# A layer of DeltaNet, attention and SwiGLU: where scores, gain rows and operand sums stand in the engines' orders

## The chip, the cores and the metric

The kernel runs on one core of a Trainium2 chip. The metric is the device time of one execution in microseconds, the median over several runs. TensorE is called PE, VectorE DVE, ScalarE ACT, GpSimd POOL and SyncE SP. Each engine works off its own list of instructions in order, and the lists meet only at semaphores.

## The reference, cut to what matters

One layer is applied to 128 context tokens and 512 latent tokens with the same weights (width 1024):

```python
sh1, sc1, g1, sh2, sc2, g2 = adaln(c, w_ada[i], b_ada[i])
h = modulate(xs, norm1_g[i], sh1, sc1)
qkv, z, bl, al, na, gt = split_in(h, w_in[i])
o_dn, _ = deltanet_branch(qkv, z, bl, al, dn_conv[i], dn_a_log[i], dn_dt_bias[i],
                          dn_norm_g[i], state_dn[:, i])
q, k, v = na_qkv(na, na_qnorm_g[i], na_knorm_g[i])
o_na = na_latent(q, k, v, cache_na_k[:, i], cache_na_v[:, i], na_rpb[i])
xs = xs + g1[:, None] * merge(o_dn, o_na, gt, w_pa[i], w_pb[i], w_out[i])
xs = xs + g2[:, None] * swiglu(modulate(xs, norm2_g[i], sh2, sc2), ffn_w1[i], ffn_w3[i], ffn_w2[i])
...
def swiglu(h, w1, w3, w2):
    return (jax.nn.silu(h @ w1) * (h @ w3)) @ w2
```

`na_latent` is an attention of 8 heads of width 64 in which a latent query reads a window of its neighbours and all context keys, with one softmax over both.

## The kernel before, in words

The 640 tokens lie along the free axis in two halves of 320 (`HALVES`), and the channels along the partitions. Most float32 products are made as three faster ones of a "big" and a "small" part (`_r` names), so that each 128 x 128 tile of weights costs six matmuls of 320 columns. A small part is a subtraction on DVE, a big part a copy on ACT.

**Opening.** While the first channels of the normed input are projected to q and k (`opening_mm`, line 1302) and to the logits of beta and the decay (`logits_mm`, lines 1318 and 1320), PE also makes the rows of shift and scale (`ada_group`, line 1276, eight blocks of a group of 512 columns each, their weights fresh from HBM in the tiles `tri`, `WAH` and `wa_last`). `ada_select(n)` (line 1295) turns such rows into columns. From these DVE makes gain and shift (lines 2669 to 2674), then the modulated channels (2681) and their small part (2687). q of channels 2p and 2p+1 needs the columns of group p. In the loop over p a group is made whole in front of the two q products, and the selection stands behind them.

**Attention** (20 steps, one for each pair of heads and each tile of 128 queries; keys of 0, 2 or 3 neighbour tiles and one tile of context). In step j the list of PE holds, in this order: shared block 4j, `scores(j + 1)` (lines 1691 and 1693), shared block 4j+1, `turn_P` of the first head of step j-1 (the transposes of line 1736), a small piece for the next pair, `turn_P` of the second head, shared block 4j+2, `values(j - 1)` (the products of P and v, line 1750), shared block 4j+3. The shared blocks (lines 1634 and 1641) are a different matrix product, `w_pa`, which fills PE while DVE and ACT make the softmax: seven rows of output in eight blocks each, at the slots in `PA_AT`. A row's last block is always slot 4(3n-1), the first of a step, and the first block of the next row is the slot behind it. All rows use PSUM banks 6 and 7, one for each half, and DVE empties them (`pa_evict`, line 3053) between two rows. Of every three steps two have the second block and all have the first and third; the fourth is there in the first step alone.

In step j DVE's list holds `-max` of both heads of step j (line 3083, which also adds the bias and copies the scores out of PSUM), `pa_evict` where a row ends, then `1/sum` and `P` of both heads of step j-1 (lines 3089 and 3092), then pieces for the next pair. ACT's holds both `exp` (line 2371) and both copies `PT` of the transposes (line 2378). `-max` waits for the scores and, since `Sx` has four buffers, for `turn_P` of two steps earlier.

**SwiGLU.** The products are of Strassen's kind: seven products (`P1` to `P7` with the operands A11, S1, S2, A12, S3, S4, A22; `product`, line 1896) for each turn. Sums and small parts of operands are made ahead on DVE (`plain_small`, line 3189; `sum_small`, 3200; `split_of_h`, 3282; `sum_down`, 3294; `hid_small`, 3300; `sum_up`, 3307; `hidden`, 3314 and 3318), big parts on ACT (2452, 2510). The lists `act_ff_steps` and `dve_ff_steps` give their order by hand; `AT_LAST`, `AT_MIDDLE` and `AT_FIRST` put some of them at given turns. In the last round POOL makes the sums S1 to S4 of the weights (`sums_of_weights`, line 3560 and on), each of which waits only for its tile to be free and its weights to be loaded. `result` (line 3331) adds a product in PSUM to the output.

Of the kernel before, what the change touches and what calls it, by code (L numbers as in the profile page):

```python
# [14 lines left out]
P = 128  # L15
# [219 lines left out]
def pe_na_steps():  # L235
    names = ["sums q 0", "sums k 0", "sums c 0", "turn c 0", "turn v 0", "scores 0", "turn k 0"]
    for j in range(PAIRS_OF_HEADS + 1):
        names += [f"scores {j + 1}"] if j + 1 < PAIRS_OF_HEADS else []
        names += [f"turn P {2 * j - 2}"] if j else []
        names += named(PE_FIRST, j)  # L240
        names += [f"turn P {2 * j - 1}", f"PV {j - 1}"] if j else []
        names += named(PE_SECOND, j)
    return names

# [50 lines left out]
def even(n):  # L295

    return place_of(n) % 2 == 0
# [33 lines left out]
    return TURNS[n - 1][0] == "up" and n > FIRST  # L331


AT_LAST = {3: ("B11 0", "D1 0"), 4: ("D2 1", "D3 1", "B22 1"), 5: ("B21 1", "D4 1")}
AT_MIDDLE = {3: ("sum D1 0",), 4: ("sum D2 1", "sum D3 1", "sum D4 1")}
AT_FIRST = {4: ("B11 0", "D1 0"), 5: ("D2 1", "D3 1", "B22 1"), 6: ("B21 1", "D4 1")}


C22_SOON = (4, 6)
# [36 lines left out]

def dve_ff_steps():
    names = ["up 0 0", "A21 1", "up 0 1", "A22 1", "A11 1", "A12 1", "t gate", "t up", "A11 2", "A21 2", "sum T1", "sum T3", "sum T2", "sum T4"]
    names += ["hid 0", "T1", "A12 2", "A22 2", "T2", "hid 1", "A11 3", "T3", "S1 3", "S2 3", "hid 2", "A12 3", "S3 3", "T4", "S4 3", "A22 3", "sum D1 2"]
    soon, late = [], ["B11 2", "D1 2"]  # L380
    for n in range(FIRST, LAST + 1):
        more = [f"{o} {n + 1}" for o in OPERANDS] if n < LAST else []
        w = dict(zip(OPERANDS, more))
        if TURNS[n][0] == "up":
            sums = [f"sum S1 {n + 1}", f"sum S2 {n + 1}"]
            ahead = [*sums, *late] if n == FIRST else [*late, *AT_FIRST.get(n, ()), *sums]
            sums_done = [f"C22 {n}", f"C11 {n}", w["S1"]] if n in C22_SOON else [f"C11 {n}", w["S1"], f"C22 {n}"]
            names += [*soon, w["A11"], *ahead, *sums_done, f"sum S3 {n + 1}", w["A12"], *AT_MIDDLE.get(n, ()), f"C12 {n}", f"sum S4 {n + 1}", f"hid1 {n}"]
            if even(n):
                names += [w["S2"], f"hid {n}", f"sum D1 {n}", w["S3"], w["S4"], w["A22"]]  # L390
                soon, late = [], [f"B11 {n}", f"D1 {n}"]
            elif TURNS[n + 1][0] == "up":
                names += [f"sum D2 {n}", f"sum D3 {n}", w["S2"], f"hid {n}", f"D2 {n}", f"sum D4 {n}", w["S3"], w["S4"], w["A22"]]
                soon, late = [f"D3 {n}", f"B22 {n}"], [f"B21 {n}", f"D4 {n}"]
            else:
                names += [f"sum D2 {n}", f"sum D3 {n}", f"hid {n}"]
                soon, late = [], []
            continue
# [21 lines left out]
def build(nc, A):  # L420
    top = ExitStack()
    with top:
# [824 lines left out]
        def _(e):  # L1247
# [79 lines left out]
            ada_select(0)  # L1327
            e.wait_ge(vec_out, 1)
            e.wait_ge(rstd_done, 1)
            for p in range(4):  # L1330
                if p == 0:
                    ada_group(1, range(0, KD // 2))
                elif p < 3:
                    ada_group(p + 1)
                for k in (2 * p, 2 * p + 1):
                    e.wait_ge(h_done, k + 1)
                    opening_mm("q", k)
                    if k == 0:
                        ada_group(1, range(KD // 2, KD))
                if p < 3:  # L1340
                    ada_select(p + 1)
                for k in (2 * p, 2 * p + 1):
                    opening_mm("k", k)
                for k in (2 * p, 2 * p + 1):
                    logits_mm(k)
            e.wait_ge(raw["q"], 1)
            for k in range(KD):
                opening_mm("v", k)
# [325 lines left out]
            def shared(slot):  # L1674
                if slot in PA_AT:
                    pa_block(*PA_AT[slot])
# [107 lines left out]

            for j in range(PAIRS_OF_HEADS):
                shared(4 * j)
                if j + 1 < PAIRS_OF_HEADS:
                    scores(j + 1)
                shared(4 * j + 1)
                if j:  # L1790
                    turn_P(2 * j - 2)
                for_next_pair(PE_FIRST, j)
                if j:
                    turn_P(2 * j - 1)
                shared(4 * j + 2)
                if j:
                    values(j - 1)
                shared(4 * j + 3)
                for_next_pair(PE_SECOND, j)
# [831 lines left out]
        def _(e):  # L2631
# [712 lines left out]
            wait(dve_ff, "sum T2")  # L3344
            sum_of_h(4, x21, t_small[:, 1, :, :])
            first_hidden()
            split_of_h(1)
            plain_small(2, "A12")
            plain_small(2, "A22")
            split_of_h(2)  # L3350
            plain_hidden(1)
            plain_small(3, "A11")
# [10 lines left out]
            for n in range(FIRST, LAST + 1):  # L3363
                if n in UPS:
# [27 lines left out]
                    sum_up("C12", n)  # L3392
                    weight_sum(n + 1, "S4")
                    hidden(1, n)
                    if even(n):
                        sum_small(n + 1, "S2")
                        hidden(0, n)
# [75 lines left out]
        def _(e):  # L3473
# [74 lines left out]
            def sums_of_weights(p):  # L3548
# [6 lines left out]
                def free(o):  # L3555
                    if slot_free(p, o):
                        wait(pe_ff, slot_free(p, o))

                free("S1")
                pool_ff.done(e.tensor_tensor(s1, a21, a22, ALU.add), f"S1 {p}")  # L3560
                free("S2")
                wait(pool_ff, f"S1 {p}")
# [32 lines left out]
```

## Time and profile before

| what | value |
|---|---|
| median of 3 runs | 1319.24 us (1318.65 to 1321.17) |
| the profiled execution | 1319.04 us, of which span 1317.2 us |
| PE busy | 1293.6 us (98%) |
| DVE busy | 970.1 us (74%) |
| ACT busy | 699.8 us (53%) |
| POOL busy | 171.2 us (13%) |
| mean granted clock of PE | 0.997 |

The profiled execution is 1.84 us longer than its span, and 0.2 us below the median. By stretches: PE is busy for 36.46 of the first 50 us, for 112.41 of the 113 us of attention (692 to 805 us), and for 391.84 of the 399.20 us of SwiGLU behind 918 us. A row of the timeline gives the start, the time from the first start to the last end, the engine, the line, the tiles and shapes, and behind "x" how many like instructions it holds; the ends of matmuls are modelled, so that rows of PE overlap, and the pace is read from one start to the next.

### The profile page before, as it was taken

The page shows a single profiled execution, that of the slowest core. Times are in us where ns is not written, and L with a number is a line of the kernel's source. Part 1 is how long each engine was busy: PE and PEld are TensorE (multiplying, and loading weights), DVE is VectorE, ACT ScalarE, POOL GpSimd, SP SyncE. Part 2 cuts the span into 40 slices and gives each one's busy share as a digit, 9 for nine tenths or more (in the row PEclk, how much of TensorE's full clock was granted, in tenths as well). Part 3 has the DMA queues.
Part 4 walks back from the last instruction along what each step waited for, and adds up shares of the span by engine and source line. Part 5 has one row for each costly group of instructions (what it writes and reads, how often), then busy time and mean ns, then how long its engine had stood idle before and what let it go on. Part 6 is the DMA issues. An engine that isn't in the chain of part 4 may idle for free.

```text
span 1317.2 us, 25979 instructions
## 1 busy us (share of the span) xinstructions
PE 1293.6 (98%) x9834; PEld 1217.2 (92%) x9834; DVE 970.1 (74%) x2230; ACT 699.8 (53%) x1578; POOL 171.2 (13%) x161
## 2 busy tenths in 40 slices
PE   6999999999999999999999999999999999999998
PEld 4898999999999999999988889999999999999998
DVE  6676867777685867767446666767999688987995
ACT  4464736465464646455365654437564355534643
POOL 1002020202002020200202220000103300041022
PEclk8999999999999999999999999999999999999999
DMA  9743533333143333324425215522223323233223
GB/s 317 233 129 96 163 103 117 113 98 117 50 139 96 115 101 102 92 64 146 139 82 178 80 57 175 157 61 56 82 80 97 89 72 97 65 97 97 77 61 105
DMA packets 207860, 144.59 MB, mean 110 GB/s; under 512 B 9471, under 2 KB 197159, under 8 KB 207607
## 3 DMA queue, kind: packets, MB, share of 16 engines
q1 hardware_dynamic: 207447, 142.79, 36.6%
q8 instruction: 79, 1.29, 0.4%
q14 instruction: 46, 0.38, 0.1%
q10 hardware_dynamic: 288, 0.13, 0.0%
HBM read 126.73 MB, written 17.99 MB: 110 GB/s over the span
## 4 chain that ended last, share of the span: by engine, by line
PE 87%; DVE 5%; ACT 2%; SPq 2%; issue 2%; DMA 1%; DVEq 0%; ACTq 0%
PE ps L1302 31%; PE ps L1896 25%; PE ps L1641 7%; PE ps L1556 3%; PE ps L1496 2%; PE ps L1563 2%; PE ps L1276 1%; PE ps L1575 1%; PE ps L1750 1%; PE ps L1388 1%; PE ps L1634 1%; PE ps L1782 1%; SPq L921 1%; PE ps L1574 1%; PE ps L1736 1%
## 5 line engine op out<-in xcount | busy, mean ns | idle before, releaser
L1302 PE MATMUL ps<-hT_r,WAH_r 128*128 128x320 f32 x624 | 154.6, 329 | 0.0
L1302 PE MATMUL ps<-xT_r,WAH_r 128*128 128x320 f32 x624 | 142.0, 309 | 0.0
L1896 PE MATMUL ps<-d_part_r,W_r 128*128 128x320 f32 x660 | 136.8, 310 | 1.1 <-DVE xT L3331 0.7
L1302 PE MATMUL ps<-hT_r,W_r 128*128 128x320 f32 x592 | 133.6, 308 | 0.0
L1896 PEld LDWEIGHTS ps<-d_part_r,W_r 128*128 128x128 f32 x660 | 107.5, 188 | 2.2 <-DVE xT L3331 1.5
L1302 PEld LDWEIGHTS ps<-hT_r,WAH_r 128*128 128x128 f32 x624 | 100.4, 189 | 9.7 <-issue 8.8
L1896 PE MATMUL ps<-t_big_r,W_r 128*128 128x320 f32 x380 | 107.5, 310 | 1.0 <-ACT naT L2510 0.5
L1302 PEld LDWEIGHTS ps<-xT_r,WAH_r 128*128 128x128 f32 x624 | 104.5, 188 | 0.0
L1896 PE MATMUL ps<-b_part,W_r 128*128 128x320 f32 x456 | 101.2, 309 | 0.0
L1302 PEld LDWEIGHTS ps<-hT_r,W_r 128*128 128x128 f32 x592 | 98.7, 188 | 0.1
L1896 PE MATMUL ps<-t_small_r,W_r 128*128 128x320 f32 x304 | 93.9, 309 | 0.0
L1302 PE MATMUL ps<-hT_r,naT_r 128*128 128x320 f32 x400 | 91.7, 310 | 0.3 <-DVE xT_r L2687 0.3
L3506 POOL TENSOR_TENSOR gm<-sqkq,dt 128x1280 f32<-128x1280 f32 x8 | 23.5, 2940 | 509.9 <-DVE Xc L2900 509.9
L1896 PEld LDWEIGHTS ps<-b_part,W_r 128*128 128x128 f32 x456 | 76.2, 188 | 0.0
L3560 POOL TENSOR_TENSOR oT<-oT 128x512 f32<-128x512 f32 (+1 forms) x12 | 19.0, 1585 | 411.4 <-PE ps L1896 280.7
L1302 PE MATMUL ps<-hT_r,WH_more 128*128 128x320 f32 x288 | 71.2, 328 | 0.6 <-DVE P6c L2891 0.5
L1302 PEld LDWEIGHTS ps<-hT_r,naT_r 128*128 128x128 f32 x400 | 66.8, 188 | 4.8 <-DVE xT_r L2687 4.0
L1896 PEld LDWEIGHTS ps<-t_big_r,W_r 128*128 128x128 f32 x380 | 69.0, 188 | 2.2 <-ACT naT L2510 1.2
L3331 DVE SCALAR_TENSOR_TENSOR xT<-ps,mods,xT 128x192 f32<-128x192 f32 (+2 forms) x132 | 51.0, 423 | 19.6 <-PE ps L1896 19.1
L1302 PE MATMUL ps<-xT_r,WH_more 128*128 128x320 f32 x288 | 65.3, 308 | 0.0
L2452 ACT ACTIVATE W_r<-oT 128x512 fp32r<-128x512 f32 (+1 forms) x101 | 61.0, 607 | 7.4 <-PE ps L1896 7.3
L1896 PEld LDWEIGHTS ps<-t_small_r,W_r 128*128 128x128 f32 x304 | 57.1, 188 | 0.0
(477 smaller groups left out, 3443.3 us busy)
## 6 DMA issues: line engine op xcount, KB each, us to landing
oT<-in_ffn_w SPq DMA_DIRECT2D x44, 512.0 KB, 5.1
W<-in_w_in SPq DMA_DIRECT2D x36, 512.0 KB, 4.6
WAH<-in_w_ada SPq DMA_DIRECT2D x16, 1024.0 KB, 6.1
naT<-in_w_in SPq DMA_DIRECT2D x24, 512.0 KB, 4.0
ext_dram<-naT SPq DMA_DIRECT2D x28, 320.0 KB, 3.9
oT<-in_ffn_w SPq DMA_DIRECT2D x32, 256.0 KB, 3.8
tA<-ext_dram SPq DMA_DIRECT2D x16, 320.0 KB, 4.0
GCB<-gc_dram SPq DMA_DIRECT2D x7, 640.0 KB, 4.5
```

The costliest lines, as they stand in the source:

```text
L921: e.dma_start(WP[i][:, 4 * j:4 * j + 4, kind * PAIR:(kind + 1) * PAIR], src).then_inc(ld_wp[i][j], 16)
L1276: m = e.matmul(ps[32 * j:32 * j + 32, bank, 0:n], csT[:, k, :], w[:, k, :], start=k < 4, stop=k >= 4, skip_group_check=True)
L1302: m = e.matmul(ps[:, bank + b, 0:n], w[:, k, :], x[:, k, a:a + n], start=k == 0 and i == 0, stop=k == KD - 1 and i == 2, skip_group_check= ...
L1496: m = e.matmul(ps[g:g + 32, 5, r:r + P], one[:, u, :], other[:, u, :], start=True, stop=True, skip_group_check=True)
L1556: m = e.matmul(ps[:, 2 + d, w * P:(w + 1) * P], kq[:, tile[d], w, :], S[:, d, :], start=True, stop=True, skip_group_check=True)
L1563: m = e.matmul(ps[:, (4, 6)[d], 0:P], XT[:, u, :], rr[:, d, :] if s else vrow[:, CT, :], start=True, stop=True)
L1641: m = e.matmul(ps[:, bank + b, 0:n], w[:, k, :], x[:, k, a:a + n], start=k == 0 and i == 0, stop=k == k_n - 1 and i == 2, skip_group_check ...
L1896: m = e.matmul(ps[:, bank, 0:HT], w[i][:, k, :], x[i][:, k, :], start=start and k == 0 and j == 0, stop=k == half - 1 and j == 2, skip_gro ...
L2452: act_ff.done(e.activation(w_big[i][:, 0:tiles_half(p), :], raw_half(p, s, j), ACT.Copy), f"{o} {p}")
L3331: m = e.scalar_tensor_tensor(x, ps[:, bank, a - half * HT:a - half * HT + w], mods[:, 2 * g + s + 40, c:c + 1], x, ALU.mult, ALU.add)
L3506: pool_dn.done(e.tensor_tensor(typed(AT[:, :, :]), kqs[:, :, 1, :].unsqueeze(1).to_broadcast([P, 2, NT, P]), typed(dtm[:, :, :]), ALU.mult ...
L3560: pool_ff.done(e.tensor_tensor(s1, a21, a22, ALU.add), f"S1 {p}")
```

## The change

It has six parts. In attention `scores(j + 1)` goes from behind the first shared block of step j to behind the third, directly in front of `values(j - 1)`. In the opening the groups of rows are made in halves between the q products, and the selections stand earlier. In SwiGLU: the small parts A12 and A22 of turn 2 go in front of the split T1 on DVE; the sums D2, D3, D4 of tile 1 go from in front of `C12 4` to behind `hid1 4` (`AT_HIDDEN`); the big and small parts of D2, D3, D4 and B21, B22 of tile 1 trade turns; and the four sums on POOL for the second turn of the last round wait for the last small part of the hidden rows (`D4`).

```diff
-AT_LAST = {3: ("B11 0", "D1 0"), 4: ("D2 1", "D3 1", "B22 1"), 5: ("B21 1", "D4 1")}
-AT_MIDDLE = {3: ("sum D1 0",), 4: ("sum D2 1", "sum D3 1", "sum D4 1")}
-AT_FIRST = {4: ("B11 0", "D1 0"), 5: ("D2 1", "D3 1", "B22 1"), 6: ("B21 1", "D4 1")}
+AT_LAST = {3: ("B11 0", "D1 0"), 4: ("B21 1", "B22 1"), 5: ("D2 1", "D3 1", "D4 1")}
+AT_MIDDLE = {3: ("sum D1 0",)}
+AT_HIDDEN = {4: ("sum D2 1", "sum D3 1", "sum D4 1")}
+AT_FIRST = {4: ("B11 0", "D1 0"), 5: ("B21 1", "B22 1"), 6: ("D2 1", "D3 1", "D4 1")}
...
+            ada_group(1, first)
+            blocks("q", 0)
+            ada_group(1, second)
+            blocks("q", 1)
+            ada_select(1)
+            blocks("k", 0, 1)
+            blocks("logits", 0, 1)
+            ada_group(2, first)
+            blocks("q", 2, 3)
+            ada_group(2, second)
+            blocks("k", 2)
+            ada_select(2)
+            blocks("k", 3)
+            blocks("logits", 2, 3)
+            ada_group(3)
+            blocks("q", 4)
+            ada_select(3)
+            blocks("q", 5)
+            blocks("k", 4, 5)
+            blocks("logits", 4, 5)
+            blocks("q", 6, 7)
...
                 shared(4 * j)
-                if j + 1 < PAIRS_OF_HEADS:
-                    scores(j + 1)
                 shared(4 * j + 1)
...
                 shared(4 * j + 2)
+                if j + 1 < PAIRS_OF_HEADS:
+                    scores(j + 1)
                 if j:
                     values(j - 1)
...
-            split_of_h(1)
             plain_small(2, "A12")
             plain_small(2, "A22")
+            split_of_h(1)
...
                     hidden(1, n)
+                    for name in AT_HIDDEN.get(n, ()):
+                        _, d, u = name.split()
+                        sum_down(int(u), d)
...
                 free("S1")
+                if TURNS[p] == ("down", (len(ROUNDS) - 1, 1)):
+                    wait(dve_ff, f"D4 {p - 2}")
                 pool_ff.done(e.tensor_tensor(s1, a21, a22, ALU.add), f"S1 {p}")
```

The lines of the changed kernel are higher than those of the kernel before: 1276 is 1278 there, 1295 is 1297, 1302 is 1304; 1634 is 1655, 1641 is 1662, 1691 and 1693 are 1712 and 1714, 1714 is 1735, 1736 is 1757, 1750 is 1771.

On PE, in attention, the end of step 1 of the kernel before (scores: 1691 and 1693; `turn_P`: 1736; `values`: 1750; a small piece: 1714; shared blocks: 1641):

```order
L1691 MATMUL ps<-WAH 128x384 x2
L1693 MATMUL ps<-ckT,WAH 128x128 x2
L1641 MATMUL ps<-xT_r,pa_big 128x320 x2
L1641 MATMUL ps<-oT_r,pa_big 128x320 x2
L1641 MATMUL ps<-xT_r,W_r 128x320 x2
L1736 MATMUL ps<-sq_c,Sx 128x128 x3
L1714 MATMUL ps<-sqn,sq_c 128x512
L1736 MATMUL ps<-sq_c,Sx 128x128 x3
...
L1641 MATMUL ps<-xT_r,W_r 128x320 x2
L1750 MATMUL ps<-PT,vrow_n 64x128 x6
```

The same end of step 1 in the changed kernel:

```order
L1757 MATMUL ps<-sq_c,Sx 128x128 x3
L1735 MATMUL ps<-sqn,sq_c 128x512
L1757 MATMUL ps<-sq_c,Sx 128x128 x3
L1662 MATMUL ps<-xT_r,pa_big 128x320 x2
L1662 MATMUL ps<-oT_r,pa_big 128x320 x2
L1662 MATMUL ps<-xT_r,W_r 128x320 x2
L1712 MATMUL ps<-WAH 128x384 x2
L1714 MATMUL ps<-ckT,WAH 128x128 x2
L1771 MATMUL ps<-PT,vrow_n 64x128 x6
```

The scores stood in front of a shared block and now stand between a shared block and the products of P and v.

On PE, in attention, the start of step 2 of the kernel before, where a row's last block (the halves apart) ends:

```order
L1634 MATMUL ps<-xT_r,pa_big 128x320
L1634 MATMUL ps<-oT_r,pa_big 128x320
L1634 MATMUL ps<-xT_r,W_r 128x320
L1691 MATMUL ps<-WAH 128x256 x2
L1693 MATMUL ps<-ckT,WAH 128x128 x2
L1634 MATMUL ps<-xT_r,pa_big 128x320
```

and in the changed kernel:

```order
L1655 MATMUL ps<-xT_r,pa_big 128x320
L1655 MATMUL ps<-oT_r,pa_big 128x320
L1655 MATMUL ps<-xT_r,W_r 128x320
L1655 MATMUL ps<-xT_r,pa_big 128x320
L1655 MATMUL ps<-oT_r,pa_big 128x320
L1655 MATMUL ps<-xT_r,W_r 128x320
...
L1757 MATMUL ps<-sq_c,Sx 128x128 x4
```

The next row's first block, which had the scores in front of it, now follows the last block of the row before at once.

On PE, in the opening, from group 2 of the rows (tile `WAH`) to the selection (line 1295) and the k products (from `oT_r`) of the kernel before:

```order
L1276 MATMUL ps<-WAH,csT 32x512 x8
L1302 MATMUL ps<-hT_r,naT_r 128x320 x2
L1302 MATMUL ps<-xT_r,naT_r 128x320 x2
L1302 MATMUL ps<-hT_r,W_r 128x320 x2
...
L1295 MATMUL ps<-sq_c,sqx 128x128 x4
L1302 MATMUL ps<-hT_r,oT_r 128x320 x2
```

and of the changed kernel:

```order
L1278 MATMUL ps<-WAH,csT 32x512 x4
L1304 MATMUL ps<-hT_r,naT_r 128x320 x2
L1304 MATMUL ps<-xT_r,naT_r 128x320 x2
L1304 MATMUL ps<-hT_r,W_r 128x320 x2
...
L1278 MATMUL ps<-WAH,csT 32x512 x4
L1304 MATMUL ps<-hT_r,oT_r 128x320 x2
L1304 MATMUL ps<-xT_r,oT_r 128x320 x2
L1304 MATMUL ps<-hT_r,W_r 128x320 x2
L1297 MATMUL ps<-sq_c,sqx 128x128 x4
```

The second half of the group went behind the two q products, and the selection behind one k product.

## Rows read from the trace of the kernel before

**Rows 1.** Waits of PE: releaser, us in total, times, longest us.

```profile
PE ps L1896 <- DVE xT L3331: 0.7, 1, 0.7
PE ps L1896 <- ACT naT L2510: 0.5, 1, 0.5
PE ps L1896 <- DVE naT L3307: 0.5, 1, 0.5
PE ps L1896 <- DVE d_part_r L3300: 0.3, 1, 0.3
```

**Rows 2.** Timeline of PE, opening: start us, us, engine, line, operation [idle before <- releaser].

```profile
32.35 1.07 PE L1276 MATMUL ps<-WAH,csT 128*32 128x512 f32 x8
34.66 1.07 PE L1276 MATMUL ps<-WAH,csT 128*32 128x512 f32 x8 [1.24 <-DMA WAH<-in_w_ada]
...
40.97 1.92 PE L1276 MATMUL ps<-wa_last,csT 128*32 128x512 f32 x16
...
44.69 0.60 PE L1295 MATMUL ps<-sq_c,sqx 128*128 128x128 f32 x4
...
48.50 0.56 PE L1302 MATMUL ps<-hT_r,naT_r 128*128 128x320 f32 x2 [0.29 <-DVE xT_r L2687]
```

**Rows 3.** The tile wa_last: its transfers and their time from issue to landing.

```profile
L921 SPq DMA_DIRECT2D wa_last<-in_w_ada x4: 729/1418/1420, 28.1 to 31.8; - x4
DMA to landing us min/median/max: 7.9/8.7/8.8
```

**Rows 4.** Timeline of PE, attention, the end of one step and the start of the next.

```profile
720.01 0.45 PE L1641 MATMUL ps<-xT_r,W_r 128*128 128x320 f32 x2
720.39 0.88 PE L1750 MATMUL ps<-PT,vrow_n 128*64 128x128 f32 x12
721.20 0.42 PE L1634 MATMUL ps<-xT_r,pa_big 128*128 128x320 f32 x1
...
721.60 0.30 PE L1634 MATMUL ps<-xT_r,W_r 128*128 128x320 f32 x1
...
722.03 0.30 PE L1634 MATMUL ps<-xT_r,W_r 128*128 128x320 f32 x1
722.26 0.92 PE L1691 MATMUL ps<-WAH 64*128 64x384 f32 x4
723.01 0.39 PE L1693 MATMUL ps<-ckT,WAH 64*128 64x128 f32 x4
723.33 0.41 PE L1634 MATMUL ps<-xT_r,pa_big 128*128 128x320 f32 x1
```

**Rows 5.** Timeline of DVE, attention, the same step and the next.

```profile
722.02 0.89 DVE L3053 SCALAR_TENSOR_TENSOR hT<-tA,ps 128x320 f32<-128x320 f32 x2 [0.34 <-PE ps L1634]
...
724.76 0.69 DVE L3083 CUSTOM_DVE_ANT_0 Sx<-ps,tri 128x512 f32<-128x512 f32 x1 [1.07 <-PE ps L1736]
...
725.99 0.16 DVE L3089 RECIPROCAL rs<-sm 128x1 f32<-128x1 f32 x1
...
726.52 0.16 DVE L3089 RECIPROCAL rs<-sm 128x1 f32<-128x1 f32 x1
```

**Rows 6.** Timeline, SwiGLU: the split T1 on DVE and PE's wait.

```profile
923.70 1.49 DVE L3282 TENSOR_TENSOR t_small_r<-t_small,t_big_r 128x1280 fp32r<-128x1280 f32 x1
...
926.53 0.82 PE L1876 MATMUL ps<-b_part,W_r 128*128 128x320 f32 x4 [0.34 <-DVE W_r L3189]
```

**Rows 7.** Timeline of DVE, POOL and PE, SwiGLU, the last round.

```profile
1269.88 0.56 DVE L3200 TENSOR_TENSOR naT_r<-naT,W_r 128x384 fp32r<-128x384 f32 x1
...
1274.16 1.26 DVE L3200 TENSOR_TENSOR w_more_r<-w_more,W_r 128x384 fp32r<-128x384 f32 x1
...
1271.65 2.19 POOL L3560 TENSOR_TENSOR oT<-oT 128x384 f32<-128x384 f32 x1 [77.11 <-PE ps L1896]
1273.99 1.02 POOL L3563 TENSOR_TENSOR naT<-oT 128x384 f32<-128x384 f32 x1
...
1282.45 0.57 PE L1896 MATMUL ps<-d_part_r,W_r 128*128 128x320 f32 x2
```

More of the change, by code:

```diff
@@ L237, in pe_na_steps @@
     for j in range(PAIRS_OF_HEADS + 1):
-        names += [f"scores {j + 1}"] if j + 1 < PAIRS_OF_HEADS else []
         names += [f"turn P {2 * j - 2}"] if j else []
         names += named(PE_FIRST, j)
-        names += [f"turn P {2 * j - 1}", f"PV {j - 1}"] if j else []
+        names += [f"turn P {2 * j - 1}"] if j else []
+        names += [f"scores {j + 1}"] if j + 1 < PAIRS_OF_HEADS else []
+        names += [f"PV {j - 1}"] if j else []
         names += named(PE_SECOND, j)
@@ L378, in dve_ff_steps @@
     names = ["up 0 0", "A21 1", "up 0 1", "A22 1", "A11 1", "A12 1", "t gate", "t up", "A11 2", "A21 2", "sum T1", "sum T3", "sum T2", "sum T4"]
-    names += ["hid 0", "T1", "A12 2", "A22 2", "T2", "hid 1", "A11 3", "T3", "S1 3", "S2 3", "hid 2", "A12 3", "S3 3", "T4", "S4 3", "A22 3", "sum D1 2"]
+    names += ["hid 0", "A12 2", "A22 2", "T1", "T2", "hid 1", "A11 3", "T3", "S1 3", "S2 3", "hid 2", "A12 3", "S3 3", "T4", "S4 3", "A22 3", "sum D1 2"]
     soon, late = [], ["B11 2", "D1 2"]
@@ L387, in dve_ff_steps @@
             sums_done = [f"C22 {n}", f"C11 {n}", w["S1"]] if n in C22_SOON else [f"C11 {n}", w["S1"], f"C22 {n}"]
-            names += [*soon, w["A11"], *ahead, *sums_done, f"sum S3 {n + 1}", w["A12"], *AT_MIDDLE.get(n, ()), f"C12 {n}", f"sum S4 {n + 1}", f"hid1 {n}"]
+            names += [*soon, w["A11"], *ahead, *sums_done, f"sum S3 {n + 1}", w["A12"], *AT_MIDDLE.get(n, ()), f"C12 {n}", f"sum S4 {n + 1}", f"hid1 {n}", *AT_HIDDEN.get(n, ())]
             if even(n):
@@ L1329, in _, with blocks @@
             e.wait_ge(rstd_done, 1)
[L1330 to L1345, printed above, removed]
+            first, second = range(0, KD // 2), range(KD // 2, KD)
+            def blocks(kind, *ks):
+                for k in ks:
+                    if kind == "logits":
+                        logits_mm(k)
+                        continue
+                    if kind == "q":
+                        e.wait_ge(h_done, k + 1)
+                    opening_mm(kind, k)
+            ada_group(1, first)
[19 more added lines that the diff above has]
+            blocks("q", 6, 7)
+            blocks("k", 6, 7)
+            blocks("logits", 6, 7)
             e.wait_ge(raw["q"], 1)
```

## The prediction

> **What bounds the kernel now.** I read the waits of PE first, then the timeline around each place that the change touches. PE is nearly always busy, so a part of the change counts only where it takes away or adds idle time of PE or time between two of its instructions; DVE, ACT and POOL count only through the moment at which PE needs what they made. The waits of PE are few and short [rows 1, 2, 6]: in the opening PE stands 1.24 us before the second half of a group of gain rows, for a transfer, and 0.29 us before the seventh q product [rows 2]; in SwiGLU there are a few waits of 0.3 to 0.7 us [rows 1, 6]. In attention PE is hardly ever idle. What PE loses there lies between its instructions. In [rows 4] the reader sees a switch of the array's shape (128*128 for shared blocks and transposes, 64*128 for scores, 128*64 for the products of P and v): within a block the starts follow each other by (722.03 - 721.60) / 3 = 0.144 us, while from 720.01 to 720.39 two products take 0.38 instead of 0.29. So leaving the full shape costs 0.09. Returning costs the same: 4 score products of 128 columns take 0.32 from 723.01 to the next block, where 4 x 128 columns at the pace of 320 columns in 0.144 would take 0.23. Before the change a step has four such switches: into the scores, out of them, into the products of P and v, out of them.
>
> **Attention, what it saves.** With the scores directly in front of the products of P and v, two of the four switches (out of the one, into the other) become one, from 64*128 to 128*64. That one is in no row. It is bounded by 0 (the two part shapes could follow freely) and 0.18 (both old switches in one). I take 0.09, what each switch in [rows 4] costs. Steps 1 to 18 have both pieces, so the saving is 18 x 0.09 = 1.6 us, with ends 0 and 3.2. The Trainium skill bears on this: its page "TensorEngine Tiling (Array Packing)", section "Key Properties", says that a change of tiling mode, unlike a change of the tile alone, drains TensorE. By that rule this switch costs as any other and the saving stays at 1.6; without it the saving would be 3.2 and the sum 1.6 us lower. No row here shows which holds.
>
> **Attention, what it costs: the bank that is emptied.** In six steps (2, 5, 8, 11, 14, 17) the first shared block ends a row of w_pa, and the next block writes the same two banks of PSUM, which DVE has to empty in between. Before, the scores lie there: the last product starts at 722.03 and so ends its pace at 722.18, the scores fill PE until 723.33, and DVE empties the two halves from 722.02 on, 0.89 in all [rows 4, 5], all of it under the scores. After the change the next block wants to start at 722.18. DVE can't start before 722.02, because it waits for the first half, whose last product starts at 721.60. Its first half is done 0.45 later, at 722.47, and PE sees it some 0.1 later: 722.55 or so. That is 0.4 us of idle PE. The second half is done at 722.91, about when PE, after three products of 0.144, comes to it at 722.99. So 6 x 0.4 = 2.4 us. DVE is free at that moment, since the two -max of the step start while PE still makes the products of P and v. The bounds of one wait are 0.3 (PE sees the first half at once) and 0.7 (PE has to wait for both), 1.8 to 4.2 in all.
>
> **Attention, what it costs: the chain to the transposes.** DVE's list is unchanged: -max of both heads of the next step stand in front of P of both heads of this one. Before, the scores are made a shared block, two transposes and more ahead of the need, and DVE does the -max early. Now the scores end right in front of the products of P and v of the same step, and the next transposes need P behind that -max. Count from the start of the last score product. DVE starts 0.42 later (as 722.02 stands to 721.60 [rows 4, 5]). Two -max of 512 columns take 725.99 - 724.76 = 1.23, one P with its reciprocal 726.52 - 725.99 = 0.53 [rows 5]; a relay of 0.1 more, and turn_P may start at 2.3 us. PE in the same time: 0.15 to the end of the scores with the switch, the products of P and v with the way back (721.20 - 720.39 = 0.81 for 12, about 1.0 for 16), the first shared block (six products of 0.144, 0.87): 2.0. In the third of steps with a second shared block missing (4, 7, 10, 13, 16, 19) PE is there about 0.2 to 0.3 early, and can lose 0.1 more before the second head's transposes, where P needs 0.53 and three or four transposes fill less. Where the second block exists (0.87 more) PE comes later than P and nothing is lost, except in the six steps in which DVE also empties the banks: 0.89 in front of P, against 0.87 of block and 0.4 of wait on PE, about 0.2. I take 6 x 0.22 + 6 x 0.2 = 2.5 us, with bounds 1.0 (only the first kind, half as long) and 4.5 (0.15 in all other steps too). The attention sum is 2.4 + 2.5 - 1.6 = +3.3 us.
>
> **The opening.** Before, group 2 is made at once: its first half from 32.35 on takes 1.0, and the second waits until 34.66 for its last transfer [rows 2]. In the changed order q of channels 2 and 3 (six pairs of products with a pace of 0.29, 1.8 us) stands between the halves: it runs from 33.4 to 35.1, after the landing at about 34.6, and the wait of 1.24 is gone. The selection moves up by one q or k product. Next is group 3. Its transfers are issued at 28.1 to 31.8 and land 7.9 to 8.8 us later [rows 3], the last by 40.6 at the latest. Before, the group starts at 40.97; after, at 40.97 - 1.24 - 0.3 = about 39.4. Its first half is done at 40.4, and the second half may wait 0.2. It ends at 41.6 or a little earlier instead of 42.8. The wait of 0.29 before q of channel 6 (from 44.69, start of the selection, to 48.50: 3.81 us on DVE and ACT) goes away as well, because the selection now stands one q product, 0.9, further ahead. The sum is 1.24 + 0.3 (restart of the rows) + 0.29 = 1.85 us, and no less than 1.2 if group 3 waits 0.6 in full. Whatever follows in the opening is released by PE, so that it moves along; with all transfers of weights behind it issued long before, I cost that at nothing, and at up to 0.6 if one is late.
>
> **SwiGLU.** T1 takes 1.49 on DVE and stands in front of two small parts which PE waits for 0.34 [rows 6]. Behind the change they come 1.4 earlier: this wait goes, -0.35. Nothing waits for T1 until turn 3. The sums D2 to D4 stand in front of `C12 4`, for which PE waits 0.5; moved behind `hid1 4` they stand in front of `hid 4`, whose copy on ACT is what PE waits for next, 0.5 [rows 1]. The work in front of `hid 4` is the same, so one wait goes and the other grows by as much: nothing, with a bound of 0.5 on either side. The operands that trade turns are made with idle DVE and ACT time around them: nothing.
>
> **The wait on POOL.** With POOL at work beside it (1273.99, 1.02), a subtraction on DVE takes 1.26 instead of 0.56 [rows 7], and there are two such. PE then waits for a hidden part and for an output addition, 0.3 and 0.7 [rows 1]. After the change POOL starts when DVE is through with these, about 1276 instead of 1271.65: both waits go, -1.0, and up to -1.3 with the restarts. But the second operand needs POOL's first two sums, 2.19 and 1.02 [rows 7], and then a subtraction on DVE, and both engines again hold each other up, since DVE makes its next small parts meanwhile; so that I expect this operand at 1281 to 1282, while its product, which runs at 1282.45 before [rows 7], would now be due at about 1281.2. So most of the gain is given back: -0.4, with ends 0 and -1.3.
>
> **The sum.** 3.3 - 1.85 - 0.35 - 0.4 = +0.7. Against the profiled execution's own 1319.04 us (span 1317.2 and 1.84 around it) this is 1319.7; that execution lies 0.2 below the median, so nothing is added. A measurement of this kernel can tell about 0.2%, 2.6 us, from no change, and this forecast lies within that.
>
> **Rivals.** *The switch wins.* The step from scores to the products of P and v is free (saving 3.2) and the chain to the transposes hides under the shared blocks (waits of 1.0), with 1.8 for the banks: -0.4 in attention, and with the other parts -3.0: 1316.0. For it speaks that DVE stands idle 1.07 before a -max in the step shown [rows 5]; against it that the emptying cannot start before its first half is made. *The chain decides.* The switch saves nothing (both old ones in one), the banks cost 0.7 each (4.2), and the chain 4.5: +8.7 at most; half way from the forecast there, +6.0 in attention, the time is 1319.04 + 6.0 - 2.6 = 1322.4, slower. It decides from the point at which the two -max and P need more than the products of P and v and one shared block, which by [rows 4, 5] is 2.3 against 2.0. *The opening gains nothing.* If group 3 is late by all of what was gained, the 1.85 are lost: 1321.5, still no change. *The new place does not bind.* If DVE's list lets the banks be emptied and P be made without PE's noticing, attention gives -1.6 and the whole -4.2: 1314.8; it would need a DVE that starts a half before PE has made it, so I give it little.
>
> **How the numbers follow.** Forecast 1319.7, with the opening that gains nothing on the same side: 0.52 together. Switch wins or new place does not bind: 0.27. The chain decides: 0.21. The range takes in the rivals near both ends and leaves out the extremes: 1315.8 to 1322.6. The chances are 0.27 faster, 0.52 the same, 0.21 slower.
>
> **What would show it.** In the profile after: second half of group 2 without a wait and group 3 starting at about 39.4; six gaps of about 0.4 before line 1655 in attention, released by line 3053's counterpart on DVE; waits of 0.1 to 0.3 before the transposes, released by P; a start-to-start time from the last scores to the first product of P and v of 0.06 + 0.09; no wait before the second weight half of turn 2; POOL's late sums at about 1276, and a wait of PE for the second sum. If attention shows no waits at all, or waits in every step, the prediction is wrong there.

## The result: slower by 0.19%

The changed kernel takes 1322.59 us in the median of 20 runs (1319.8 to 1325.2), the kernel before 1320.1 us beside it (1318.65 to 1321.94). The ratio is 1.0019 with a 95% interval of 1.0013 to 1.0025, so it is 2.5 us slower. The profiled execution has a span of 1320.7 us, 3.5 more than before. The forecast was +0.7 us, no change; it took 2.6 us to be the least that a measurement of this kernel can tell, but with 20 runs on either side the interval is 0.8 us on either side.

Followed instruction by instruction (both kernels have the same 9834 matmuls), PE is 1.34 us ahead after the opening, where 1.85 were forecast. It stays there until attention, is 3.07 us behind at its end (a loss of 4.4, forecast 3.3) and 3.52 behind at the merge of both branches, for which the forecast had no term; 2.94 behind after the move of T1 (a gain of 0.58, forecast 0.35); and 3.52 behind after the wait on POOL (a loss of 0.57, forecast a gain of 0.4).

The waits of PE in the changed kernel, as in [rows 1] (releaser, us in total, times, longest):

```profile
PE ps L1757 <- DVE Sx L3113: 2.3, 2, 1.7
PE ps L1655 <- DVE hT L3074: 1.9, 6, 0.4
PE ps L1917 <- DVE xT L3352: 1.9, 2, 1.0
...
PE ps L1917 <- ACT naT L2531: 1.3, 1, 1.3
PE ps L1735 <- ACT ss L2418: 0.8, 1, 0.8
PE ps L1662 <- DVE yB L3184: 0.6, 1, 0.6
```

The second line is the emptying of the banks, six times as forecast. The first line is the chain to the transposes: not twelve short waits but two, one of them long. The third is the wait on POOL. The last is the one at the merge.

**Opening.** The timeline of PE, to be read beside [rows 2]:

```profile
33.27 0.56 PE L1304 MATMUL ps<-hT_r,naT_r 128*128 128x320 f32 x2
...
35.22 1.06 PE L1278 MATMUL ps<-WAH,csT 128*32 128x512 f32 x8
...
39.77 1.06 PE L1278 MATMUL ps<-wa_last,csT 128*32 128x512 f32 x8
41.06 1.06 PE L1278 MATMUL ps<-wa_last,csT 128*32 128x512 f32 x8 [0.23 <-DMA wa_last<-in_w_ada]
...
47.27 0.45 PE L1304 MATMUL ps<-hT_r,naT_r 128*128 128x320 f32 x2
```

The q products stand where the wait of 1.24 was, the second half of group 2 has none, and q of channel 6 starts at 47.27 instead of 48.50. Group 3 pays 0.23 for its transfer, as the sum had allowed.

**Attention, the banks and the switch.** Timeline of PE, and of DVE, at the step of [rows 4, 5]:

```profile
719.81 0.39 PE L1714 MATMUL ps<-ckT,WAH 64*128 64x128 f32 x4
720.13 0.88 PE L1771 MATMUL ps<-PT,vrow_n 128*64 128x128 f32 x12
...
721.77 0.31 PE L1655 MATMUL ps<-xT_r,W_r 128*128 128x320 f32 x1
722.38 0.38 PE L1655 MATMUL ps<-xT_r,pa_big 128*128 128x320 f32 x1 [0.31 <-DVE hT L3074]
```

```profile
721.75 0.88 DVE L3074 SCALAR_TENSOR_TENSOR hT<-tA,ps 128x320 f32<-128x320 f32 x2 [0.36 <-PE ps L1655]
```

From the four score products to the products of P and v it takes 720.13 - 719.81 = 0.32, just what it took from the scores to a shared block in [rows 4]. So a switch between the two part shapes costs the same 0.09 as any other, and one switch a step was saved, 1.6 us in all. Here the Trainium skill can be read beside the row: its page "TensorEngine Tiling (Array Packing)", section "Key Properties", has a change of mode drain TensorE, and the trace agrees, with 0.09. The next block starts 722.38 - 721.77 = 0.61 behind the last product instead of 0.15: 0.46 for each of six steps, 2.8 us, where 2.4 were forecast.

**Attention, the long wait.** Timeline of POOL, DVE and PE:

```profile
729.43 6.68 POOL L3560 TENSOR_TENSOR tri<-tri 128x128 f32<-128x128 f32 x16 [15.80 <-DMA tri<-rpb_table_dram]
```

```profile
733.76 0.16 DVE L3110 RECIPROCAL rs<-sm 128x1 f32<-128x1 f32 x1
733.96 2.44 DVE L3113 TENSOR_SCALAR Sx<-Sx,rs 128x512 f32<-128x512 f32 x1
736.32 0.15 DVE L3110 RECIPROCAL rs<-sm 128x1 f32<-128x1 f32 x1
736.50 0.48 DVE L3113 TENSOR_SCALAR Sx<-Sx,rs 128x512 f32<-128x512 f32 x1
```

```profile
736.45 0.66 PE L1757 MATMUL ps<-sq_c,Sx 128*128 128x128 f32 x4 [1.73 <-DVE Sx L3113]
```

A scaling of P that takes 0.48 takes 2.44, and it ends 0.29 after POOL's run of 16 bias additions ends (736.11). Its reciprocal stands behind two -max that began at 732.54. In the kernel before, the two -max of that step begin at 730.52 and P is made in 0.50 and 0.49, though POOL's run is there too (728.97 to 736.01):

```profile
728.97 7.04 POOL L3536 TENSOR_TENSOR tri<-tri 128x128 f32<-128x128 f32 x16 [14.86 <-DMA tri<-rpb_table_dram]
```

```profile
732.52 0.50 DVE L3092 TENSOR_SCALAR Sx<-Sx,rs 128x512 f32<-128x512 f32 x1
732.95 0.15 DVE L3089 RECIPROCAL rs<-sm 128x1 f32<-128x1 f32 x1
733.13 0.49 DVE L3092 TENSOR_SCALAR Sx<-Sx,rs 128x512 f32<-128x512 f32 x1
```

So P does not meet POOL for the first time by coming late: it meets the same run in both orders, and of these two traces it is held in that of the new order alone. The prediction did not look at POOL here at all. The other late wait before the transposes is 0.58 us, where the products of P and v are four instead of twelve or sixteen:

```profile
784.40 0.44 PE L1771 MATMUL ps<-PT,vrow_n 128*64 128x128 f32 x4
...
786.51 1.07 PE L1757 MATMUL ps<-sq_c,Sx 128*128 128x128 f32 x6 [0.58 <-DVE Sx L3113]
```

**SwiGLU.** The wait for A12 and A22 is gone. Of the two waits around the sums D2 to D4 the first went and the second grew from 0.5 to 1.3, so that they cancel, as forecast. At the end of the list, timelines of POOL, DVE and PE beside [rows 7]:

```profile
1279.10 1.02 POOL L3586 TENSOR_TENSOR oT<-oT 128x384 f32<-128x384 f32 x1 [81.61 <-DVE d_part_r L3321]
1280.26 1.15 POOL L3589 TENSOR_TENSOR naT<-oT 128x384 f32<-128x384 f32 x1
```

```profile
1281.52 1.29 DVE L3221 TENSOR_TENSOR oT_r<-oT,W_r 128x384 fp32r<-128x384 f32 x1 [0.98 <-POOL naT L3589]
1282.73 0.66 DVE L3352 SCALAR_TENSOR_TENSOR xT<-ps,mods,xT 128x192 f32<-128x192 f32 x2
```

```profile
1283.45 0.55 PE L1917 MATMUL ps<-d_part_r,W_r 128*128 128x320 f32 x2 [0.96 <-DVE xT L3352]
...
1285.99 0.56 PE L1917 MATMUL ps<-d_part_r,W_r 128*128 128x320 f32 x2 [0.96 <-DVE xT L3352]
```

PE's two old waits are gone, a gain of 1.5 (2.94 to 1.44 behind). But DVE now stands 0.98 for POOL's second sum, and its small part takes 1.29 beside POOL's next one; the output additions queued behind it come late, and PE waits 0.96 twice, 2.1 with the restarts.

### The profile page after: what moved, and what is told of

The parts are those of the page before. It is cut to its first block, busy times and chain, and to the rows that moved or that the text cites. A ratio compares the mean times of both kernels' runs of the same rounds, so it can differ in the third digit from the quotient of the medians.

```text
span 1320.7 us, 25981 instructions
## 1 busy us (share of the span) xinstructions
PE 1292.9 (98%) x9834; PEld 1217.9 (92%) x9834; DVE 972.0 (74%) x2230; ACT 701.0 (53%) x1578; POOL 169.1 (13%) x161
## 3 DMA queue, kind: packets, MB, share of 16 engines
q8 instruction: 79, 1.29, 0.4%
## 4 chain that ended last, share of the span: by engine, by line
PE 90%; DVE 4%; SPq 2%; DMA 2%; ACT 1%; issue 1%; POOL 0%; DVEq 0%; POOLq 0%; ACTq 0%
PE ps L1304 31%; PE ps L1917 27%; PE ps L1662 7%; PE ps L1577 3%; PE ps L1897 2%; PE ps L1517 2%; PE ps L1584 2%; SPq L923 1%; PE ps L1596 1%; PE ps L1278 1%; PE ps L1409 1%; PE ps L1803 1%; PE ps L1757 1%; PE ps L1876 1%; PE ps L1771 1%
```

## The experiments

Each run is timed against the kernel before; the interval of a ratio is about 0.0009 on either side, 1.2 us, so that only differences of more than that count alone. For the difference between two of these runs the limit is wider, about 1.6 us (1.2 times the root of two).

**The attention part alone**, the kernel before with only the move of `scores`:

> The kernel before with the scores moved behind the third shared block and nothing else. From the traces of before and after, PE loses 4.9 us between the start of attention and the merge behind it. Theory 1: all of this belongs to the moved scores, so about +4.5 us (1324.6). Theory 2: some of it, the 0.8 us before the second sums and the 0.4 us before the merge, comes only because the opening brings PE there 1.3 us earlier, ahead of transfers that do not move; then about +3.3 us.

Measured: 1322.12 us against 1320.22, ratio 1.0016 (1.0007 to 1.0024), 1.9 us slower, less than either theory said. In its trace PE loses 2.7 us between the start and the end of attention and gains 0.4 at the merge.

**All but the attention part**, the scores back behind the first block:

> The changed kernel with the scores back behind the first shared block. Theory 1: the opening's 1.3 us and T1's 0.5 us stay, the wait on POOL costs 0.6 us: -1.3 us (1318.8). Theory 2: the opening's gain is lost at the next transfer that does not move, in attention: about 0 us.

Measured: 1319.45 us, ratio 0.9995 (0.9986 to 1.0003), 0.8 us faster, between the two theories. Beside the changed kernel, the attention part costs 2.5 + 0.8 = 3.3 us there, just the forecast's number, against 1.9 alone. The difference of 1.4 us is within the limit. What the traces show of it: alone, PE's longest wait for P is 0.6 us instead of 1.7, and the wait of 0.8 before the sums of k is not there. That this comes from the moment at which attention begins is not shown. In the trace of change_without_pool_wait, a run below, attention begins within 0.2 us of where it begins in attention_alone, and PE waits 1.7 us for a P of 2.42; in that of small_bias_after it begins there as well, and PE waits 1.0 before the sums of k. The runs on POOL below say what makes the long P.

**Without the wait on POOL**:

```diff
-                if TURNS[p] == ("down", (len(ROUNDS) - 1, 1)):
-                    wait(dve_ff, f"D4 {p - 2}")
```

> As all_but_attention, without POOL's wait for the last hidden part. If the trace is read rightly, PE's two late waits of 0.96 us for additions behind POOL go and the old waits (0.3 and 0.7 us) come back: 0.5 us faster than all_but_attention, -1.9 us against the kernel before. If the late waits come from elsewhere, no difference from all_but_attention.

Measured: 1318.18 us, ratio 0.9982 (0.9973 to 0.9991): 2.0 us faster than before, and 1.3 faster than with the wait. The two waits of 0.96 are gone from its trace and the old 0.3 and 0.7 are back. So opening and T1 together give 2.0, against a forecast of 2.2, and the wait costs, where a gain of 0.4 was forecast. The same from two other sides:

> The kernel before with POOL's wait alone. By the prediction's sum it would be 0.4 us faster. By the traces with the wait it is 0.6 us slower where PE's granted clock stays at 1.00 behind the two late waits, and 2.0 us slower where it falls (three traces of six): about +1.3 us in the median.

Measured: 1320.71 against 1319.72, ratio 1.0006 (0.9997 to 1.0015), 1.0 us slower.

> The changed kernel without POOL's wait. Taken from the kernel without the attention part, the wait costs 1.3 us in the medians; if it costs the same here, this is +1.2 us against the kernel before. If the attention part and the wait on POOL are not additive, it is another number: +2.0 us if the wait costs only the 0.6 us that the trace of the changed kernel shows.

Measured: 1321.18 against 1319.72, ratio 1.0008 (0.9999 to 1.0017), 1.5 us slower; the changed kernel with the wait is 2.5 slower. Three pairs thus put the wait at 1.3, 1.0 and 1.0 us. Each has an uncertainty of about its own size; all three have the sign that the forecast did not.

Part of the price is the clock. The windows of the changed kernel, and of all_but_attention (columns: PE, PEld, DVE, ACT, POOL busy, PEclk, share of DMA, GB/s):

```profile
1280.00:1284.00 4.00, 3.04 (x22) 2.78 (x21) 3.02 (x5) 2.29 (x5) 3.52 (x4) 1.00 0.64 187
1284.00:1288.00 4.00, 3.04 (x23) 2.77 (x22) 4.00 (x10) 1.58 (x4) 1.33 (x2) 1.00 0.00 0
```

```profile
1280.00:1284.00 4.00, 2.47 (x12) 2.21 (x13) 4.00 (x9) 1.94 (x5) 1.78 (x2) 0.86 0.00 0
1284.00:1288.00 4.00, 4.00 (x25) 3.96 (x24) 1.93 (x6) 1.26 (x4) 1.01 (x1) 0.71 0.61 181
```

In the first the granted clock stays at 1.00 (2.4 GHz, the higher of its two levels) through both waits of 0.96. In the second it falls to 0.50 (1.2 GHz, the lower level) at the second wait, and PE loses 2.0 us over the stretch instead of 0.57. Of seven traces with the wait in front of POOL's first sum, three show the fall and four do not; of the other traces, none. PE loses time over the stretch in all seven, 0.6 us in the four and 2.0 to 2.2 in the three; in the traces without any wait on POOL its place moves by less than 0.1. That PE's waits bring it on is not shown, only that it came with them.

**Why PE waits there.** One output addition of DVE goes ahead of the small part that waits for POOL:

```diff
-                    sum_small(n + 1, "S1")
                     result(n, "y12b")
+                    sum_small(n + 1, "S1")
```

> As all_but_attention (POOL waits in front of its first sum), with one output addition on DVE (y12b of the first turn of the last round) ahead of the small part that stands for POOL's second sum. If PE waits because this addition, which frees its bank, is queued behind the small part, PE's first late wait (0.96 us) shrinks to about 0.3 and the kernel is 0.6 us faster than all_but_attention (1318.9). If PE waits for the small part itself, no difference.

Measured: 1319.03 us, ratio 0.9993 (0.9985 to 1.0002), no difference. Its trace shows why:

```profile
1277.62 0.53 PE L1916 MATMUL ps<-d_part_r,W_r 128*128 128x320 f32 x2 [0.45 <-DVE oT_r L3220]
...
1280.67 0.56 PE L1916 MATMUL ps<-d_part_r,W_r 128*128 128x320 f32 x2 [1.50 <-DVE xT L3351]
```

The first wait shrinks from 0.96 to 0.45, and the second grows from 0.96 to 1.50. PE stood for the addition queued on DVE; with that out of the way it stands for the small part itself and, longer than before, for the next addition. So the queue on DVE is what PE sees first, and the late sums are the cause behind it: without POOL's wait, in no_pool_wait, both waits are gone.

**POOL waits in front of its second sum**, so that the first is made early:

> As all_but_attention, with POOL's wait for the last hidden part in front of its second sum and not the first. Theory 1: what the wait in front of the first sum costs comes from the first small part behind it, which stands 1 us for POOL's second sum with an output addition queued behind it on DVE; with the first sum made early this wait goes, and the gain of the undisturbed small parts stays: PE's waits of 0.3, 0.7, 0.96 and 0.96 us all go, 1 to 1.5 us faster than no_pool_wait (1316.9). Theory 2: POOL's later sums are late as well, and it is no faster than no_pool_wait (1318.2).

Measured: 1317.84 us against 1319.87, ratio 0.9982 (0.9973 to 0.9990): 2.0 us faster than before, as without any wait. In its trace PE gains 0.44 us over the stretch, of which the medians show nothing. Theory 2 holds: the first of the late waits is gone, the second (0.98) stays.

**The six steps.** The scores at the old place where a row of w_pa ends, at the new one elsewhere:

```diff
+                if j + 1 < PAIRS_OF_HEADS and j in PA_OUT:
+                    scores(j + 1)
                 shared(4 * j + 1)
...
-                if j + 1 < PAIRS_OF_HEADS:
+                if j + 1 < PAIRS_OF_HEADS and j not in PA_OUT:
                     scores(j + 1)
```

> The changed kernel, with the scores at their old place in the six steps in which a row of w_pa ends and at the new place in the others. If the emptying of the banks costs 0.4 to 0.5 us in each of the six steps, as the trace of the changed kernel shows, and each of the six gives a switch of 0.09 back, it is about 2.2 us faster than the changed kernel (1320.4). If the six waits only move to the next transposes, which P holds up, it is about 0.5 us faster.

Measured: 1319.23 us against 1319.87, ratio 0.9993 (0.9984 to 1.0002): 3.1 us less than the changed kernel, in differences from the kernel before. PE is 1.20 us ahead of the kernel before when attention begins and 1.52 ahead at its end, and the cover is back:

```profile
720.73 0.31 PE L1656 MATMUL ps<-xT_r,W_r 128*128 128x320 f32 x1
720.97 0.92 PE L1713 MATMUL ps<-WAH 64*128 64x384 f32 x4
...
722.04 0.41 PE L1656 MATMUL ps<-xT_r,pa_big 128*128 128x320 f32 x1
```

So with the six exceptions the change of place is worth 0.3 us to PE instead of costing 4.4, more than either expectation. The six waits themselves are 2.8 of this. Of the rest 1.7 is the long P, which is not there in this trace (its scalings are listed below), though P meets POOL's run of 727.73 to 734.79 here too: it starts at 732.49 and takes 0.56. That it is spared because of the six exceptions, and not by chance, is not shown.

**P ahead of -max** on DVE:

> The changed kernel with DVE's list turned: 1/sum and P of a step ahead of -max of the next. Theory 1: the waits before the transposes (0.58 and 1.73 us in its trace) come from DVE's order, P behind a -max that the late scores hold up; then they go, and it is 1 to 2.5 us faster than the changed kernel, with the six waits for the banks left. Theory 2: P is late because exp is, on ACT; then no gain.

Measured: 1320.91 us against 1319.87, ratio 1.0007 (0.9998 to 1.0016): 1.5 us less than the changed kernel, which alone does not exceed the limit. No wait for P is left in its trace, as theory 1 had it; the waits for the banks are 3.0 us in all instead of 1.9: the emptying now stands behind two P more in DVE's list.

**POOL's bias additions cut short**, in the changed kernel and in the kernel before:

> The changed kernel with POOL's addition of the bias cut to one element per partition for the pairs of heads behind the first (the bias of these is left as it was). In the trace of the changed kernel one P takes 2.44 us on DVE instead of 0.48, until POOL's run of 16 additions ends, and PE waits 1.73 us. If it is POOL beside it that stretches P, no P is longer than 0.6 us here and the time is 0.5 to 1.7 us less than the changed kernel's, as often as the collision occurs there. If the long P has another cause, it stays.

> The control to small_bias_after: the kernel before with POOL's addition of the bias cut to one element per partition for the pairs of heads behind the first. In the trace of the kernel before no P is longer than 0.65 us and PE does not wait for one, so if POOL matters only where the late scores push P into its run, nothing changes here (1320). If POOL's additions slow DVE and PE in any order, it is 1 us or more faster as well.

Measured: 1321.16 us against 1319.87 for the first, ratio 1.0010 (1.0001 to 1.0019), 1.2 us less than the changed kernel, as expected but within the limit; 1319.68 against 1319.67 for the second, ratio 1.0001 (0.9992 to 1.0009). The 16 scalings of P of 512 columns, grouped over the whole of attention (busy us, mean ns of one), in the kernel before, the changed kernel, the attention part alone, the six steps, and the changed kernel with the short additions:

```profile
L3092 DVE TENSOR_SCALAR Sx<-Sx,rs 128x512 f32<-128x512 f32 x16 | 8.3, 517 | 0.6
```

```profile
L3113 DVE TENSOR_SCALAR Sx<-Sx,rs 128x512 f32<-128x512 f32 x16 | 10.4, 652 | 0.6
```

```profile
L3093 DVE TENSOR_SCALAR Sx<-Sx,rs 128x512 f32<-128x512 f32 x16 | 9.9, 618 | 0.6
```

```profile
L3116 DVE TENSOR_SCALAR Sx<-Sx,rs 128x512 f32<-128x512 f32 x16 | 8.4, 527 | 0.6
```

```profile
L3113 DVE TENSOR_SCALAR Sx<-Sx,rs 128x512 f32<-128x512 f32 x16 | 7.8, 488 | 0.6
```

With POOL's work cut short no P is longer than 0.50, so the long P needs POOL beside it, and the kernel before, whose P are all short, has nothing to gain from a shorter POOL. The gain is smaller than the wait: in the trace of small_bias_after PE still loses 3.5 us in attention, since other waits, for ACT, appear (1.0 and 0.4 before the small pieces).

POOL beside it is not enough, though. In the traces with the full additions nearly every P of 512 columns meets them, and it takes 0.49 to 0.78 us, while POOL's next addition is stretched from 0.45 to between 0.63 and 0.71. Only three are held for long: 2.44 and 2.42 us in the changed kernel with and without POOL's wait in SwiGLU, and 2.00 in attention_alone. These three start 0.02 to 0.04 us ahead of POOL's next addition. So do three others, in attention_alone, late_but_in_six_steps and p_ahead_of_max, which take 0.74 to 0.78; what decides between them is open. So whether a P is held seems to hang on some hundredths of a microsecond, and the wait of 1.7 us is a coincidence of this kind, if one that both of these orders show at the same step.

The Trainium skill says on its page "SBUF — State Buffer", section "SBUF: two separate sides", that VectorE, in some of its instructions, and GpSimd share a pair of ports which one of them locks for its whole instruction while the other stands still. The trace agrees that P stands still; that it stood through the rest of a run of 16 additions, one every 0.42 us, and not through one, is more than the page says.

**Another way to save the switch.** The scores stay behind the first block, and the products of P and v of two steps earlier go directly behind them:

> As no_pool_wait, with the scores at their old place behind the first shared block and the products of P and v of two steps earlier directly behind them, which also makes two switches of shape into one. Theory 1: the switch is worth 0.09 us in 18 steps and nothing new waits, since the scores and the products still cover the emptying of the banks: 1.6 us faster than no_pool_wait, -3.5 us against the kernel before. Theory 2: the switch from scores to the products of P and v gives nothing, or ACT, whose output copy now comes later, makes PE wait: no gain over no_pool_wait.

Measured: 1321.08 us against 1320.22, ratio 1.0007 (0.9998 to 1.0016), and 2.9 us slower than no_pool_wait. In its trace PE waits 2.7 us for -max in three places, 1.0 us for 1/sum in two and some 1.3 us for ACT before the small pieces, where the kernel before has none. There is no gain, as theory 2 had it, but a loss, and most of the waits are for DVE and not for ACT; which of the moved waits sets it off was not pursued.

**The best of it**, the six steps with POOL's wait in front of the second sum, and the same with P ahead of -max:

> late_but_in_six_steps with POOL's wait moved in front of its second sum, the two best single pieces together. If their effects add, 1.3 us faster than late_but_in_six_steps and some 0.3 us faster than pool_waits_at_second: -2.0 to -2.3 us against the kernel before. If the attention part gives nothing net, the same as pool_waits_at_second.

> As six_steps_pool_second, with 1/sum and P ahead of -max on DVE, as in p_ahead_of_max. Twelve switches at 0.09 us are 1.1 us; the waits before the transposes (0.6 us in the trace of late_but_in_six_steps) go: another 0.6 us faster than six_steps_pool_second, -2.8 us against the kernel before. If P first delays the emptying of the banks, as in p_ahead_of_max (3.0 us of waits for it instead of 1.9), it is no faster or slower than six_steps_pool_second.

Measured: 1317.55 us against 1319.67, ratio 0.9982 (0.9974 to 0.9991), and 1317.15, ratio 0.9984 (0.9975 to 0.9993). Both are faster than the kernel before, by 2.1 and 2.5 us, and than the changed kernel, by 4.6 and 5.0; and neither can be told from no_pool_wait, the opening and T1 with the scores where they were. In the trace of the first PE loses 0.4 us in attention (it waits 0.95 for ACT before the sums of k and 0.58 for P), in that of the second it gains 0.8; both are under what the runs can tell.

## Why the prediction was wrong

- **Attention.** By the medians the sum of +3.3 us was right where the other parts stand beside it (3.3), and high for the part alone (1.9); in the trace of the changed kernel PE loses 4.4. That the medians meet the sum is luck, since its terms do not. The switch (1.6) and the banks (2.4, measured 2.8) held. The chain to the transposes was put at twelve waits of 0.2 us, 2.5; there was one, of 0.58, and 0.83 before the sums of k that waits for ACT. The step that failed there is the count of what DVE and PE do meanwhile. It gave every step two -max of 512 columns, 1.23 us. Of the six steps without the second block only two have them; in the others a -max has 384 or 128 columns and takes 0.55 or 0.29 instead of 0.69. It gave every step twelve or sixteen products of P and v, while the one step that did wait has four, and it left out the small pieces for the next pair behind these products: 0.47 in four products in the other of the two steps. For the six steps that empty the banks its 0.2 does not even follow from its own numbers: 0.3 (2.3 against 2.0) + 0.89 - 0.87 - 0.4 is less than nothing, and no wait of PE for P is listed in them. In the place of these waits came one of 1.73 for a P which POOL held up. That term was not in the sum, and not every trace with the late scores has it.
- **The wait on POOL.** This is the step that turned the result. It was put at -0.4, with ends 0 and -1.3; by the medians it costs 1.0 to 1.3 us, by the traces 0.6 where the granted clock stays at 1.00 and 2.0 to 2.2 where it falls. The gain of 1.3 to 1.5 from the undisturbed small parts came as forecast, and the second operand was late as forecast. What was missed is that DVE is the one that waits for POOL's second sum, with the output additions queued behind, so that PE waits twice instead of once; and then the granted clock may fall behind these waits. The first could be read from the lists: the small part of S1 waits for POOL's second sum, and an output addition that frees a bank stands right behind it.
- **Opening, T1, the sums D2 to D4.** 1.85, 0.35 and 0 were forecast; 1.34, 0.58 and 0 are seen in the trace of the changed kernel, and 2.0 for the first two in the runs. Group 3 does wait for its transfer (0.23), and its start moved by 1.2 and not 1.5, so that the 0.3 for the restart of the rows did not show. The gain is not there in every execution. In nine of the twelve traces with the new opening PE leaves it 0.8 to 1.5 us ahead of the kernel before, in the other three level with it (0.02 ahead to 0.18 behind). In these three the granted clock was 0.50 (1.2 GHz, the lower of two levels) for about 14 us from 17 us on, in the nine for 3 to 7. One trace with the old opening, pool_wait_alone, has the 14 us too: PE comes to the second half of group 2 so late that the wait of 1.24 is not there, and so there is none to save.
- **The total.** With the wait on POOL at +1.1, the mean of its three measurements, instead of -0.4 the sum is +2.2, and the result is +2.5. So by the medians this one term is nearly all of the difference, and the attention terms err in both directions and cancel. In the single trace of the changed kernel, 2.8 us behind the forecast, it is shared out otherwise: 1.1 come from attention, 1.0 from the wait on POOL, 0.5 from the opening and 0.45 from the merge, less 0.2 for T1. PE loses 0.5 or 0.6 at the merge in traces with the old attention as well (small_bias_before, no_pool_wait), so it is not clear that it belongs to the change. The rival that ends slower named the chain as its cause and was wrong in that: the price came from POOL, in two places, neither of them among the rivals. That the time still lies at the upper end of the stated range is luck, for it was this rival that put the end there. The base was low as well: the median of the 20 runs before is 1320.1, 1.1 above the execution from which the sum started.

## What to carry to other kernels

Where a change puts a wait into one engine's list, cost what is queued behind the wait on every engine that waits for it in turn, here DVE behind POOL and PE behind DVE; here the disturbance that the wait takes away was worth less than that. A piece of work that separates two uses of the same PSUM bank is cover: moving it here saved a switch of 0.09 us and laid open 0.46. And look at what POOL does beside the instructions of DVE that an edit moves: a scaling that passed POOL's run in 0.50 us at one time took 2.44 at another, so that such a cost can be given only as a chance.

## What was not expected of the hardware

A scaling on DVE which takes 0.48 us took 2.44 us, until a run of POOL's additions ended. And PE's granted clock falls from 1.00 (2.4 GHz) to 0.50 (1.2 GHz) for some 3.5 us at 71 to 75 us in some executions of one and the same opening. PE has no gap before it or in it, but just ahead of the products in which it falls PE makes, for 2.1 us, 20 products of a single column each. In the kernel before:

```profile
69.12 2.29 PE L1376 MATMUL ps<-sq_c,sqkq 128*128 128x1 f32 x20
```

All sixteen traces have these, with the fall or without, so they do not settle by themselves whether it comes. The windows of no_pool_wait and, as it is without the fall, of the kernel before:

```profile
70.00:72.00 2.00, 2.00 (x12) 2.00 (x12) 0.00 (x0) 1.97 (x4) 0.00 (x0) 0.69 0.23 66
72.00:74.00 2.00, 2.00 (x9) 2.00 (x8) 0.73 (x4) 1.82 (x4) 0.00 (x0) 0.50 0.71 256
```

```profile
70.00:72.00 2.00, 2.00 (x18) 2.00 (x18) 0.85 (x2) 1.97 (x3) 0.00 (x0) 1.00 0.08 18
72.00:74.00 2.00, 2.00 (x15) 1.89 (x13) 0.00 (x0) 1.97 (x6) 0.00 (x0) 1.00 0.70 203
```

Eight of the sixteen traces show it, with the new opening or the old, at a price of 1.3 to 1.4 us each. A profiled execution with it and one without it differ by as much as most edits of this study, which is why the offsets above are read stretch by stretch and not from the span.
